# The diagonal 16x16 blocks of a chunk inverted one to a partition, with four DMAs through DRAM

## The chip, the cores and the metric

One Trainium2 chip, eight cores, the same program on each core with its own inputs, no exchange between cores. The metric is the device time in microseconds (us) of the slowest core. The profile is one execution, taken on the slowest core (core 0).

## The reference

One layer of a network over 1024 tokens of width 1024 and 256 context tokens, with three branches: latent attention, a short convolution and an RWKV-7 recurrence in both directions. The change lies in the recurrence:

```python
def step(S, inp):
    r_t, w_t, k_t, v_t, kk_t, a_t = inp
    s_kk = jnp.einsum('bhvk,bhk->bhv', S, kk_t)
    S = S * w_t[:, :, None, :] - s_kk[..., None] * (kk_t * a_t)[:, :, None, :] + v_t[..., None] * k_t[:, :, None, :]
    y = jnp.einsum('bhvk,bhk->bhv', S, r_t) if emit else None
    return S, y
```

It has 8 heads of 64x64 state. A chunked form computes it for 128 tokens at once: the influence of the tokens of a chunk on each other is a strictly triangular 128x128 matrix N for each head, and what is needed is X = (I - N)^-1 (up to the sign kept in N).

## The kernel before

Every core runs the whole recurrence for the chunks it needs, and then the rest of the layer for its own 128 tokens. The phases are start, project, recurrence, settle, attention, gate_branches and merge_out, one after the other with a barrier between them. Only recurrence does other work after the change (start builds one constant tile in another way).

recurrence goes over 13 chunks (STEPS), each of 128 tokens and 8 heads. Heads are handled in two groups of four (s = 0, 1). A software pipeline runs with v from -2 to 13. In iteration v:

- chunk v+2 is prepared ("made"): the gates on ScalarE (Scalar.gates, exps), the cumulated decay on VectorE (Vector.cumulate, L900 to L903), centring and operands on GpSimd (Pool.centre, operands, L1026 to L1042) and VectorE (Vector.operands, L912 and L913).
- chunk v+1 gets its matrix and its diagonal blocks ("blocked"): TensorE makes the scores (Tensor.scores, L620), VectorE copies the strict triangle into nt (Vector.scores, L921) and GpSimd cuts out the eight 16x16 diagonal blocks of each head with a mask (Pool.cut, L1003). VectorE then packs them by a reduce (L930), adds the identity (L933) and inverts them row by row (substitute: a shuffle L939, a multiply L940, an add L942, for each of 15 rows), all blocks of the 128 partitions at once, 8 heads wide. GpSimd spreads the result into a 128x128 block diagonal matrix (Pool.spread_blocks, L1013), and TensorE transposes it (x1_turn, L701).
- chunk v ("here") goes through two levels that join 16x16 inverses to 32x32 and those to 64x64: level_w (L708), a predicated copy on VectorE (Vector.level, L950), level_x (L722, L725).
- chunk v-1 ("solved") is applied to the state: rhs, solve, add and ends on TensorE, z and state on VectorE, decays on GpSimd.

Each engine has one hand-written order, and an instruction waits for nothing but semaphores and its place in that order. Three orders matter here.

TensorE in iteration v: scores(v+1), level_w(v, 1), up(v+2), rhs(v-1), level_x(v, 1), keys(v+1), solve and level_w(v, 2), add, turns, solve, level_x(v, 2), ends(v-1), turns, (outs), x1_turn(v+1). So x1_turn(v+1) stands ahead of scores(v+2).

VectorE in iteration v: z(v-1), scores(v+1), level(v, 1), blocks(v+1), three rows, cumulate(v+2), nine rows, level(v, 2), three rows, blocks_done, operands(v+2), state(v-1), rows(v+3).

SyncE (the queue SP) in recurrence: eleven loads of weights of 512 KB for a side product (SIDE, L1061), each from the fourth on waiting for a product on TensorE (side_mm), then one load of 2048 KB (L1064) and one of 512 KB (L1066) near chunk 10. TensorE computes five side products at v = -2, three at v = -1 behind up, and three at v = -1 behind keys.

nt is doubled by chunk (nt[v % 2]); x_block, block and row are single.

Of the kernel before, what the change touches and what calls it, by code (L numbers as in the profile page):

```python
# [12 lines left out]
P = 128  # L13
# [241 lines left out]
BLOCK = 16  # L255
LEVELS = range(4, 6)


def make_masks(nc, keep, work, link):
# [30 lines left out]
    for b in range(blocks):  # L290
        link(nc.gpsimd.affine_select(out=keep.block_ident[:], in_=keep.block_ident[:], compare_op=ALU.not_equal, fill=1.0,
                                     base=-b * BLOCK, pattern=[[0, HEADS], [-1, BLOCK]], channel_multiplier=1))

# [229 lines left out]

def recurrence(nc, sem, io, keep, stack):
# [36 lines left out]
    xm, xt, xinv, own_block = ([four(f"{name}{s}") for s in range(2)] for name in ("xm", "xt", "xinv", "own_block"))  # L561
# [5 lines left out]
    block, x_block, row = (sb(f"{name}", [P, HEADS, BLOCK]) for name in ("block", "x_block", "row"))  # L567
# [21 lines left out]
    cut_done, x1t_done, across_done = map(two, ("cut_done", "x1t_done", "across_done"))  # L589
# [294 lines left out]
    class Vector:  # L884
# [30 lines left out]
        def scores(self, v, s):  # L915
            dve = self.eng
            dve.wait_ge(score_mm[s], v + 1)

            wait(dve, w_mm[s], (v - 1) * TOP)
            wait(dve, across_done[s], v - 1)  # L920
            nc.vector.copy_predicated(keep.nt[v % 2][s][:], keep.m_strict[:], front_ps[:, s]).then_inc(masked[s], 1)  # L921

        def blocks(self, v):
# [53 lines left out]
    class Pool:  # L977
# [21 lines left out]
        def cut(self, v, s):  # L999
            pool = self.eng  # L1000
# [52 lines left out]
    with nc.Block() as block_of_engines:  # L1053
        @block_of_engines.sync
        def _(sp):
# [7 lines left out]
            sp.wait_ge(key_done, EMIT)  # L1063
            sp.dma_start(keep.gate_raw, gate_weights(io, 0)).then_inc(gate_in, 16)  # L1064
            sp.wait_ge(wda_done, EMIT)
            sp.dma_start(keep.uv, io["uv"]).then_inc(uv_in, 16)  # L1066
# [97 lines left out]
        def _(dve):  # L1164
# [3 lines left out]
            for b in range(2):  # L1168
                for s in groups:
                    t.link(nc.vector.memset(keep.nt[b][s][:], 0.0))  # L1170
            dve.wait_ge(unit_done, 1)
            for v in range(-2, STEPS + 1):
# [859 lines left out]
```

## Time and profile before

| what | value |
|---|---|
| median of two runs | 1033.98 us (1017.93 and 1050.02) |
| profiled execution | 1019.02 us |
| its span on core 0, first to last instruction | 1017.3 us (cores: 1004.9 to 1017.3) |
| TensorE busy (share of the span) | 873.1 us (86%) |
| VectorE busy | 586.1 us (58%) |
| ScalarE busy | 313.5 us (31%) |
| GpSimd busy | 308.5 us (30%) |
| mean granted TensorE clock, core 0 | 0.917 |

The recurrence takes about 280 to 765 us of the span. A row of the timeline gives the start, the duration, the engine and line, output<-input, and in brackets how long the engine was idle before it and what released it. Durations of groups are means.

### The profile page before, as it was taken

The page shows a single profiled execution, that of the slowest core. Times are in us where ns is not written, and L with a number is a line of the kernel's source. Part 1 is how long each engine was busy: PE and PEld are TensorE (multiplying, and loading weights), DVE is VectorE, ACT ScalarE, POOL GpSimd, SP SyncE. Part 2 cuts the span into 40 slices and gives each one's busy share as a digit, 9 for nine tenths or more (in the row PEclk, how much of TensorE's full clock was granted, in tenths as well). Part 3 has the DMA queues.
Part 4 walks back from the last instruction along what each step waited for, and adds up shares of the span by engine and source line. Part 5 has one row for each costly group of instructions (what it writes and reads, how often), then busy time and mean ns, then how long its engine had stood idle before and what let it go on. Part 6 is the DMA issues. An engine that isn't in the chain of part 4 may idle for free. (4 is left out here: it accounts for less than half of the span.)

```text
span 1017.3 us, 14183 instructions; the slowest of 8 cores (1004.9 to 1017.3 us)
## 1 busy us (share of the span) xinstructions
PE 873.1 (86%) x5508; PEld 689.1 (68%) x5508; DVE 586.1 (58%) x1295; ACT 313.5 (31%) x585; POOL 308.5 (30%) x305
## 2 busy tenths in 40 slices
PE   6958999999877598778877887788989998998996
PEld 1347878888734597678877786787875444768953
DVE  1484467210148899999999999998602701342222
ACT  3542122010013243344334433443423222441001
POOL 5033111111074464556455545564202030000000
PEclk9979999999988788889887998898986999999999
DMA  9901101102351000000000002000004785303950
GB/s 271 313 21 42 42 21 42 34 29 88 93 166 63 0 2 2 1 1 2 2 1 1 1 2 104 1 1 2 2 1 141 224 272 155 135 1 113 331 199 21
DMA packets 16871, 74.78 MB, mean 74 GB/s; under 512 B 1826, under 2 KB 2082, under 8 KB 14500
## 3 DMA queue, kind: packets, MB, share of 16 engines
q1 hardware_dynamic: 16372, 71.90, 21.6%
q10 hardware_dynamic: 432, 1.97, 0.6%
q8 instruction: 44, 0.72, 0.3%
q14 instruction: 23, 0.19, 0.1%
HBM read 71.37 MB, written 2.49 MB: 73 GB/s over the span
## 5 line engine op out<-in xcount | busy, mean ns | idle before, releaser
L725 PE MATMUL turned_ps<-xt,wp 128*128 128x128 f32 x208 | 45.0, 404 | 66.4 <-DVE wp L950 66.4
L940 DVE TENSOR_TENSOR row<-row,block 128x8 f32<-128x8 f32 (+14 forms) x195 | 89.7, 460 | 6.7
L380 PE MATMUL in_ps<-h_hi,in_hi 128*128 128x512 f32 (+1 forms) x312 | 80.6, 367 | 8.7 <-ACT h_hi L504 8.7
L725 PEld LDWEIGHTS turned_ps<-xt,wp 128*128 128x128 f32 x208 | 41.7, 307 | 68.1 <-DVE wp L950 68.0
L457 POOL TENSOR_TENSOR in_lo<-in_raw,in_hi 128x1024 fp32r<-128x1024 f32 x13 | 32.0, 2465 | 175.1 <-ACT in_hi L477 175.1
L380 PE MATMUL in_ps<-h_lo,in_hi 128*128 128x512 f32 (+1 forms) x312 | 79.7, 364 | 2.6 <-DVE h_lo L413 1.4
L380 PE MATMUL in_ps<-h_hi,in_lo 128*128 128x512 f32 (+1 forms) x312 | 79.4, 364 | 0.0
L942 DVE TENSOR_TENSOR x_block<-x_block,row 128x8 f32<-128x8 f32 (+14 forms) x195 | 72.5, 372 | 6.7
L380 PEld LDWEIGHTS in_ps<-h_hi,in_hi 128*128 128x128 f32 x312 | 53.1, 192 | 19.3 <-ACT h_hi L504 10.0
L1013 POOL TENSOR_TENSOR x1t<-x_block,block_mask 128x512 f32<-128x512 f32 x26 | 37.7, 1473 | 91.1 <-DVEq L945 91.1
L802 ACT ACTIVATE th<-front_ps,half_bias 128x128 f32<-128x128 f32 x104 | 28.3, 384 | 116.4 <-PE front_ps L658 116.4
L380 PEld LDWEIGHTS in_ps<-h_lo,in_hi 128*128 128x128 f32 x312 | 52.5, 191 | 14.2 <-DVE h_lo L413 3.5
L380 PEld LDWEIGHTS in_ps<-h_hi,in_lo 128*128 128x128 f32 x312 | 52.8, 192 | 10.0 <-POOL in_lo L457 0.5
L424 DVE COPY rk<-in_ps 128x1280 f32<-128x1280 f32 x10 | 14.9, 1492 | 74.7 <-PE in_ps L380 74.7
L708 PE MATMUL work_ps<-xm,nt 128*128 128x128 f32 x416 | 54.2, 284 | 0.2 <-ACT xm L855 0.2
L708 PEld LDWEIGHTS work_ps<-xm,nt 128*128 128x128 f32 x416 | 49.3, 194 | 3.0 <-ACT xm L855 0.5
L1003 POOL TENSOR_TENSOR own_block<-nt,block_mask 128x512 f32<-128x512 f32 x26 | 32.6, 1274 | 49.7 <-DVE nt L921 49.7
L620 PE MATMUL front_ps<-ar,bk 64*128 64x128 f32 x416 | 45.8, 290 | 2.0 <-DVE bk L913 1.9
L620 PEld LDWEIGHTS front_ps<-ar,bk 64*128 64x128 f32 x416 | 40.8, 192 | 7.6 <-DVE bk L913 3.7
L939 DVE STREAM_SHUFFLE row<-x_block 128x8 f32<-128x8 f32 (+14 forms) x195 | 45.8, 235 | 0.0
L477 ACT ACTIVATE in_hi<-in_raw 128x1024 fp32r<-128x1024 f32 x13 | 13.8, 1060 | 99.2 <-PE in_ps L380 95.1
L858 ACT ACTIVATE xinv<-turned_ps 128x512 f32<-128x512 f32 x26 | 15.5, 598 | 92.4 <-PE turned_ps L725 92.4
(286 smaller groups left out, 1883.8 us busy)
## 6 DMA issues: line engine op xcount, KB each, us to landing
rk<-w_in_dram SPq DMA_DIRECT2D x22, 512.0 KB, 6.2
wm<-wm_dram SPq DMA_DIRECT2D x8, 1024.0 KB, 19.8
in_raw<-w_in_dram SPq DMA_DIRECT2D x16, 512.0 KB, 3.6
rk<-w_merge_dram SPq DMA_DIRECT2D x3, 2048.0 KB, 9.2
gate_raw<-w_merge_dram SPq DMA_DIRECT2D x3, 2048.0 KB, 12.3
br_w<-w_merge_dram SPq DMA_DIRECT2D x6, 1024.0 KB, 15.2
x_in<-x_dram SPq DMA_DIRECT2D x10, 512.0 KB, 22.8
po_w<-w_out_dram SPq DMA_DIRECT2D x1, 4096.0 KB, 15.6
```

The lines of the kernel that those rows point to most:

```text
L380: last = nc.tensor.matmul(out_ps[:, b, a:e], w[:, b, k * P:(k + 1) * P], h[:, k, a:e], start=k == 0 and w is w_hi and h is hi, stop=k == K ...
L457: nc.gpsimd.tensor_tensor(w_lo[:, n % 2, :], raw[:, n % RAWS, :], w_hi[:, n % 2, :].bitcast(F32), ALU.subtract).then_inc(w_lo_done, 1)
L620: last = nc.tensor.matmul(front_ps[:, s, p, :], bk[v % 2][feats(s), i, p, :], query[feats(s), p, :], start=True, stop=True)
L708: last = nc.tensor.matmul(work_ps[s][:, p, :], keep.nt[v % 2][s][:, p, :], xm[s][:, p, :], start=True, stop=True)
L725: last = nc.tensor.matmul(turned_ps[s][:, p, :], wp[:, p, :], xt_now[:, p, :], start=True, stop=True)
L802: last = nc.scalar.activation(th[:, m, p, :], front_ps[:, m, p, :], ACT.Tanh, scale=0.5, bias=keep.half_bias[:, i:i + 1])
L858: nc.scalar.activation((xt if n <= TOP else xinv)[s][:], turned_ps[s][:], ACT.Copy).then_inc(xt_done[s], 1)
L939: link(nc.vector.stream_shuffle(row[:, :, j + 1:], x_block[:, :, j + 1:], row_j))
L940: link(nc.vector.tensor_tensor(row[:, :, j + 1:], row[:, :, j + 1:], block[:, :, j:j + 1].broadcast_to([P, HEADS, BLOCK - 1 - j]), ALU.mult))
L942: link(nc.vector.tensor_tensor(x_block[:, :, j + 1:], x_block[:, :, j + 1:], row[:, :, j + 1:], ALU.add))
L1003: nc.gpsimd.tensor_tensor(own_block[s][:], keep.nt[v % 2][s][:], keep.block_mask[:], ALU.mult).then_inc(cut_done[s], 1)
L1013: nc.gpsimd.tensor_tensor(split(x1t[s][:], P // BLOCK), blocks, split(keep.block_mask[:], P // BLOCK), ALU.mult).then_inc(x1t_done[s], 1)
```

## The change

The 64 diagonal blocks of a chunk (8 heads, 8 blocks) are called systems, and each gets a partition of its own. After the strict triangle of both groups stands in nt, SP writes the whole of nt (512 KB) to a DRAM tensor, in runs of 128 elements. A second DMA reads the diagonal blocks back as a tile system of 64 partitions x 16 x 16, in runs of 16 elements (64 bytes): a head's matrix has 128*128 elements and a pitch of 128*128+128, so that from one block to the next is always 16*128+16 elements. VectorE adds the identity into inverse and eliminates column by column with rank-one updates: for j = 1 to 14 a multiply of a column by a row with both broadcast, and an add. SP writes inverse (64 KB) to a second DRAM tensor, 1 KB for each partition, and a fourth DMA reads it back into x_block in the old layout (128 partitions x 8 heads x 16), again in runs of 64 bytes. GpSimd's spread_blocks and all behind it are as before. The cut, the reduce and the shuffles are gone. Seven columns come ahead of level(v, 2) and seven behind it. cumulate now comes ahead of all of them. The identity tile is made by a strided memset.

SP issues these DMAs in a loop over the chunks, behind the eleven side loads. Of each pair the second waits for the first to land. The loads of 2048 KB and 512 KB come behind the DMAs of chunk 9.

```diff
@@ make_masks
     link(nc.gpsimd.memset(keep.block_ident[:], 0.0))
-    for b in range(blocks):
-        link(nc.gpsimd.affine_select(out=keep.block_ident[:], in_=keep.block_ident[:], compare_op=ALU.not_equal, fill=1.0,
-                                     base=-b * BLOCK, pattern=[[0, HEADS], [-1, BLOCK]], channel_multiplier=1))
+    link(nc.gpsimd.memset(flat(keep.block_ident[:])[:, 0::BLOCK + 1], 1.0))
...
+def whole_of(io):
+    return io["whole"][:, 0:P * P].rearrange("h (p t) -> p h t", t=P)
+
+def diagonal_of(io):
+    turn = BLOCK * P + BLOCK
+    return io["whole"].rearrange("h (b x) -> (h b) x", x=turn)[:, 0:BLOCK * P].rearrange("q (i t) -> q i t", t=P)[:, :, 0:BLOCK]
...
@@ Vector
+            wait(dve, whole_sent, 16 * (v - 1))
+            nc.vector.copy_predicated(keep.nt[v % 2][s], keep.m_strict[:], front_ps[:, s]).then_inc(masked[s], 1)
...
-            for s in range(2):
-                dve.wait_ge(cut_done[s], v + 1)
-                wait(dve, x1t_done[s], v)
-                last = nc.vector.reduce_sum(block[:, s * PAIRS:(s + 1) * PAIRS, :],
-                                            own_block[s][:].rearrange("p u (b i) -> p u i b", i=BLOCK), AX.X)
-            link(last)
-            link(nc.vector.tensor_tensor(x_block[:], block[:], keep.block_ident[:], ALU.add))
+            dve.wait_ge(system_in, 16 * (v + 1))
+            wait(dve, inverse_sent, 16 * v)
+            link(nc.vector.tensor_tensor(inverse[:], system[:], keep.block_ident[:], ALU.add))
-        def substitute(self, rows):
+        def eliminate(self, rows):
             for j in rows:
-                row_j = [i - i % BLOCK + j for i in range(32)]
-                link(nc.vector.stream_shuffle(row[:, :, j + 1:], x_block[:, :, j + 1:], row_j))
-                link(nc.vector.tensor_tensor(row[:, :, j + 1:], row[:, :, j + 1:],
-                                             block[:, :, j:j + 1].broadcast_to([P, HEADS, BLOCK - 1 - j]), ALU.mult))
-                link(nc.vector.tensor_tensor(x_block[:, :, j + 1:], x_block[:, :, j + 1:], row[:, :, j + 1:], ALU.add))
+                below, right = slice(0, j), slice(j + 1, BLOCK)
+                shape = [SYSTEMS, j, BLOCK - 1 - j]
+                link(nc.vector.tensor_tensor(outer[:, below, right], inverse[:, below, j:j + 1].broadcast_to(shape),
+                                             system[:, j:j + 1, right].broadcast_to(shape), ALU.mult))
+                link(nc.vector.tensor_tensor(inverse[:, below, right], inverse[:, below, right], outer[:, below, right], ALU.add))
@@ Pool
-        def cut(self, v, s):
-            pool.wait_ge(masked[s], v + 1)
-            wait(pool, block_done, v)
-            nc.gpsimd.tensor_tensor(own_block[s][:], keep.nt[v % 2][s][:], keep.block_mask[:], ALU.mult).then_inc(cut_done[s], 1)
         def spread_blocks(self, v, s):
-            pool.wait_ge(block_done, v + 1)
+            pool.wait_ge(block_in, 16 * (v + 1))
@@ sync, behind the eleven side loads
+            for v in range(STEPS):
+                for s in range(2):
+                    sp.wait_ge(masked[s], v + 1)
+                sp.dma_start(whole_of(io), keep.nt_all[v % 2][:]).then_inc(whole_sent, 16)
+                sp.wait_ge(whole_sent, 16 * (v + 1))
+                sp.dma_start(system[:], diagonal_of(io)).then_inc(system_in, 16)
+                sp.wait_ge(block_done, v + 1)
+                sp.dma_start(io["inverse"].rearrange("h b i j -> (h b) i j"), inverse[:]).then_inc(inverse_sent, 16)
+                sp.wait_ge(inverse_sent, 16 * (v + 1))
+                for s in range(2):
+                    wait(sp, x1t_done[s], v)
+                sp.dma_start(x_block[:], io["inverse"].rearrange("h b i j -> (b i) h j")).then_inc(block_in, 16)
+                if v == EMIT - 2:
+                    sp.wait_ge(key_done, EMIT)
+                    sp.dma_start(keep.gate_raw, gate_weights(io, 0)).then_inc(gate_in, 16)
+                    sp.wait_ge(wda_done, EMIT)
+                    sp.dma_start(keep.uv, io["uv"]).then_inc(uv_in, 16)
...
@@ vector, iteration v
                 if here:
                     for s in groups:
                         t.level(v, s, 1)
-                if blocked:
-                    t.blocks(v + 1)
-                    t.substitute(range(14, 11, -1))
                 if made:
                     t.cumulate(v + 2)
                 if blocked:
-                    t.substitute(range(11, 2, -1))
+                    t.begin(v + 1)
+                    t.eliminate(range(1, BLOCK // 2))
                 if here:
                     for s in groups:
                         t.level(v, s, 2)
                 if blocked:
-                    t.substitute(range(2, -1, -1))
+                    t.eliminate(range(BLOCK // 2, BLOCK - 1))
                     t.blocks_done()
@@ gpsimd, iteration v
-                if blocked:
-                    for s in groups:
-                        t.cut(v + 1, s)
@@ scratch
+    io["whole"] = nc.dram_tensor("whole_scratch", (HEADS, STEP_OF_HEAD), F32).ap()
+    io["inverse"] = nc.dram_tensor("inverse_scratch", (HEADS, BLOCKS, BLOCK, BLOCK), F32).ap()
```

## Rows read from the trace of the kernel before

**Rows 1.** The page, part 2: busy tenths of 40 slices of 25 us.
```profile
DVE  1484467210148899999999999998602701342222
```

**Rows 2.** Waits, 330 to 760 us: who waited for whom, total us, times, longest.
```profile
POOL x1t L1013 <- DVEq L945: 85.2, 12, 7.8
PE turned_ps L725 <- DVE wp L950: 66.4, 11, 10.8
```

**Rows 3.** Timeline of GpSimd: spread_blocks of chunks 0, 11 and 12.
```profile
324.96 2.92 POOL L1013 TENSOR_TENSOR x1t<-x_block,block_mask 128x512 f32<-128x512 f32 x2 [5.96 <-DVEq L945]
...
693.78 2.94 POOL L1013 TENSOR_TENSOR x1t<-x_block,block_mask 128x512 f32<-128x512 f32 x2 [6.35 <-DVEq L945]
723.13 2.48 POOL L1013 TENSOR_TENSOR x1t<-x_block,block_mask 128x512 f32<-128x512 f32 x2 [7.76 <-DVEq L945]
```

**Rows 4.** Groups of instructions, 330 to 760 us: count, busy us, mean ns.
```profile
L940 DVE TENSOR_TENSOR row<-row,block 128x8 f32<-128x8 f32 (+4 forms) x180 | 82.6, 459 | 6.2
L942 DVE TENSOR_TENSOR x_block<-x_block,row 128x8 f32<-128x8 f32 (+4 forms) x180 | 67.0, 372 | 6.2
L939 DVE STREAM_SHUFFLE row<-x_block 128x8 f32<-128x8 f32 (+4 forms) x180 | 42.2, 235 | 0.0
L930 DVE TENSOR_REDUCE block<-own_block 128x64 f32<-128x512 f32 x24 | 23.6, 1025 | 0.0
```

**Rows 5.** Timeline, chunk 5's iteration: TensorE from scores to solve, the mask, the gates.
```profile
459.83 1.69 PE L620 MATMUL front_ps<-ar,bk 64*128 64x128 f32 x16
...
461.94 1.34 DVE L921 COPY_PREDICATED nt<-m_strict,front_ps 128x512 f32<-128x512 uint8 x2
...
465.60 2.18 ACT L802 ACTIVATE th<-front_ps,half_bias 128x128 f32<-128x128 f32 x8 [5.05 <-PE front_ps L658]
...
474.46 2.05 PE L708 MATMUL work_ps<-xm,nt 128*128 128x128 f32 x16
...
478.53 1.14 PE L753 MATMUL solve_ps<-p,xinv 64*64 64x64 f32 x16
```

**Rows 6.** Timeline, the same iteration: GpSimd's centring beside VectorE's rows.
```profile
471.49 1.04 POOL L1026 TENSOR_TENSOR cum<-cum,mid 128x512 f32<-128x512 f32 x1 [3.63 <-DVE mid L903]
471.55 1.03 DVE L940 TENSOR_TENSOR row<-row,block 128x32 f32<-128x32 f32 x1
...
472.61 0.19 DVE L942 TENSOR_TENSOR x_block<-x_block,row 128x32 f32<-128x32 f32 x1
...
480.12 1.27 POOL L1042 TENSOR_TENSOR bk<-rk,g_e 128x512 f32<-128x512 f32 x1
```

**Rows 7.** Timeline, first iterations: TensorE after 5.53 us of idleness.
```profile
326.27 1.12 PE L701 MATMUL work_ps<-ident,x1t 128*128 128x128 f32 x4 [5.53 <-POOL x1t L1013]
...
328.98 3.09 PE L620 MATMUL front_ps<-ar,bk 64*128 64x128 f32 x16
...
332.00 2.92 PE L708 MATMUL work_ps<-xm,nt 128*128 128x128 f32 x16
332.11 0.73 DVE L921 COPY_PREDICATED nt<-m_strict,front_ps 128x512 f32<-128x512 uint8 x1 [0.29 <-PE front_ps L620]
```

**Rows 8.** Stretches: busy time of PE, PEld, DVE, ACT, POOL; then PEclk, DMA share, GB/s.
```profile
480.00:485.10 5.10, 0.00 (x0) 0.00 (x0) 4.62 (x19) 0.30 (x1) 1.31 (x2) 0.90 0.00 0
485.20:489.00 3.80, 3.80 (x18) 3.80 (x19) 3.20 (x14) 0.62 (x2) 0.42 (x1) 0.50 0.00 0
```

**Rows 9.** DMA issues: count, KB of each, median us from issue to landing.
```profile
in_raw<-w_in_dram SPq DMA_DIRECT2D x16, 512.0 KB, 3.6
...
out_dram<-po_res SPq DMA_DIRECT2D x2, 256.0 KB, 2.0
cols<-cols_dram SPq DMA_DIRECT2D x1, 120.0 KB, 2.9
```

**Rows 10.** Timeline of SyncE and VectorE: last side loads, and chunk 0's mask.
```profile
299.46 1.39 DVE L921 COPY_PREDICATED nt<-m_strict,front_ps 128x512 f32<-128x512 uint8 x2
...
309.22 2.04 SPq L1061 DMA_DIRECT2D tok<-w_in_dram  x2
```

More of the change, by code:

```diff
@@ L255 @@
 BLOCK = 16
+BLOCKS = P // BLOCK
+SYSTEMS = HEADS * BLOCKS
+STEP_OF_HEAD = P * P + P
 LEVELS = range(4, 6)
@@ L560, in recurrence @@
     tok = [sb(f"tok{b}", [P, 3, PAIRS, P]) for b in range(3)]
-    xm, xt, xinv, own_block = ([four(f"{name}{s}") for s in range(2)] for name in ("xm", "xt", "xinv", "own_block"))
+    xm, xt, xinv = ([four(f"{name}{s}") for s in range(2)] for name in ("xm", "xt", "xinv"))
     x1t = [four(f"x1t{s}") for s in range(2)]
@@ L566, in recurrence @@
     across = [sb(f"across{s}", [P, PAIRS, P // 2]) for s in range(2)]
-    block, x_block, row = (sb(f"{name}", [P, HEADS, BLOCK]) for name in ("block", "x_block", "row"))
+    x_block = sb("x_block", [P, HEADS, BLOCK])
+    system, inverse, outer = (sb(name, [SYSTEMS, BLOCK, BLOCK]) for name in ("system", "inverse", "outer"))
     kept = [[four(f"kept{b}{s}") for s in range(2)] for b in range(2)]
@@ L588, in recurrence @@
     score_mm, masked, kept_mm, raw_done, kept_done = map(two, ("score_mm", "masked", "kept_mm", "raw_done", "kept_done"))
-    cut_done, x1t_done, across_done = map(two, ("cut_done", "x1t_done", "across_done"))
+    x1t_done, across_done = map(two, ("x1t_done", "across_done"))
+    whole_sent, system_in, inverse_sent, block_in = map(one, ("whole_sent", "system_in", "inverse_sent", "block_in"))
     x_mm, x_done, w_mm, w_done, xt_mm, xt_done = map(two, ("x_mm", "x_done", "w_mm", "w_done", "xt_mm", "xt_done"))
@@ L920, in scores, with begin @@
             wait(dve, across_done[s], v - 1)
-            nc.vector.copy_predicated(keep.nt[v % 2][s][:], keep.m_strict[:], front_ps[:, s]).then_inc(masked[s], 1)
-        def blocks(self, v):
+            wait(dve, whole_sent, 16 * (v - 1))
+            nc.vector.copy_predicated(keep.nt[v % 2][s], keep.m_strict[:], front_ps[:, s]).then_inc(masked[s], 1)
+        def begin(self, v):
             dve, link = self.eng, self.link
-            for s in range(2):
-                dve.wait_ge(cut_done[s], v + 1)
-                wait(dve, x1t_done[s], v)
-                last = nc.vector.reduce_sum(block[:, s * PAIRS:(s + 1) * PAIRS, :],
-                                            own_block[s][:].rearrange("p u (b i) -> p u i b", i=BLOCK), AX.X)
-            link(last)
-            link(nc.vector.tensor_tensor(x_block[:], block[:], keep.block_ident[:], ALU.add))
-        def substitute(self, rows):
+            dve.wait_ge(system_in, 16 * (v + 1))
+            wait(dve, inverse_sent, 16 * v)
+            link(nc.vector.tensor_tensor(inverse[:], system[:], keep.block_ident[:], ALU.add))
+        def eliminate(self, rows):
             link = self.link
             for j in rows:
-                row_j = [i - i % BLOCK + j for i in range(32)]
-                link(nc.vector.stream_shuffle(row[:, :, j + 1:], x_block[:, :, j + 1:], row_j))
-                link(nc.vector.tensor_tensor(row[:, :, j + 1:], row[:, :, j + 1:],
-                                             block[:, :, j:j + 1].broadcast_to([P, HEADS, BLOCK - 1 - j]), ALU.mult))
-                link(nc.vector.tensor_tensor(x_block[:, :, j + 1:], x_block[:, :, j + 1:], row[:, :, j + 1:], ALU.add))
+                below, right = slice(0, j), slice(j + 1, BLOCK)
[3 more added lines that the diff above has]
+                link(nc.vector.tensor_tensor(inverse[:, below, right], inverse[:, below, right], outer[:, below, right], ALU.add))
         def blocks_done(self):
@@ L997, in outs @@
             last.then_inc(kept_done[s], 1)
-        def cut(self, v, s):
-            pool = self.eng
-            pool.wait_ge(masked[s], v + 1)
-            wait(pool, block_done, v)
-            nc.gpsimd.tensor_tensor(own_block[s][:], keep.nt[v % 2][s][:], keep.block_mask[:], ALU.mult).then_inc(cut_done[s], 1)
         def spread_blocks(self, v, s):
             pool = self.eng
-            pool.wait_ge(block_done, v + 1)
+            pool.wait_ge(block_in, 16 * (v + 1))
             wait(pool, xt_mm[s], (v - 1) * TOP + 1)
@@ L1061, in _ @@
                 sp.dma_start(side_w[n % len(side_w)], src).then_inc(side_in[n % len(side_w)], 16)
[L1063 to L1066, printed above, removed]
+            for v in range(STEPS):
[15 more added lines that the diff above has]
+                    sp.dma_start(keep.uv, io["uv"]).then_inc(uv_in, 16)
             sp.wait_ge(gate_in, 16)
@@ L1169, in _ @@
                 for s in groups:
-                    t.link(nc.vector.memset(keep.nt[b][s][:], 0.0))
+                    t.link(nc.vector.memset(keep.nt[b][s], 0.0))
             dve.wait_ge(unit_done, 1)
@@ L1869, in phases @@
         keep.m_level = [sb(f"m_level{j}", [P, PAIRS, P], U8) for j in LEVELS]
-        keep.block_mask, keep.block_ident = sb("block_mask", [P, PAIRS, P]), sb("block_ident", [P, HEADS, BLOCK])
+        keep.block_mask, keep.block_ident = sb("block_mask", [P, PAIRS, P]), sb("block_ident", [SYSTEMS, BLOCK, BLOCK])
         keep.r = sb("r", [P, PAIRS, OWN])
@@ L1899, in phases @@
             keep.state = sb("state", [P, 3, PAIRS, P])
-            keep.nt = [[sb(f"nt{b}{s}", [P, PAIRS, P]) for s in range(2)] for b in range(2)]
+            keep.nt_all = [sb(f"nt{b}", [P, HEADS, P]) for b in range(2)]
+            keep.nt = [[keep.nt_all[b][:, s * PAIRS:(s + 1) * PAIRS, :] for s in range(2)] for b in range(2)]
             keep.wp = [[sb(f"wp{s}{j}", [P, PAIRS, P]) for j in LEVELS] for s in range(2)]
```

## The prediction

> **What bounds the kernel now.** I read the page's slices first, then the waits, and then one iteration of the timeline. In the recurrence VectorE is busy to nine tenths in 15 slices on end [rows 1]. The waits agree: GpSimd's spreading of the inverted blocks and TensorE's second level wait for VectorE, 85.2 and 66.4 us in total [rows 2]. So one chunk costs what VectorE has to do for it. From chunk 0 to chunk 11 that is (693.78 - 324.96)/11 = 33.5 us a chunk, and 29.35 us for the last [rows 3]. The shuffles, multiplies and adds take (82.6 + 67.0 + 42.2)/12 = 16.0 us of it, the reduces 23.6/12 = 2.0 us [rows 4]. TensorE is second and not far behind. From the start of scores at 459.83 to the end of level_w(v, 2) at 476.51 it works nearly without a gap, 16.7 us, and on to 479.67 [rows 5]; then it idles for 5 us [rows 8].
>
> **What the change removes and adds on VectorE.** It removes the 18.0 us above with some 2 us of gaps. It adds one small add and 28 multiplies and adds on 14 to 56 elements a partition. A small one takes 0.19 us where GpSimd leaves it alone, and the next instruction starts 0.24 us behind its start [rows 6], so 28 x 0.24 = 6.7 us. Beside GpSimd it is longer: the multiply at 471.55 takes 1.03 us, to the end of GpSimd's instruction of 471.49 [rows 6]. That is why L940 and L942 have means of 0.459 and 0.372 us [rows 4]; against about 0.22 us the excess is 15 x (0.24 + 0.15) = 5.9 us a chunk. The Trainium skill, SBUF — State Buffer, "SBUF: two separate sides", calls the ports that both engines use an exclusive lock, held for the whole instruction; the trace agrees (1.03 against 0.19 us). GpSimd's centring and operands last from 471.49 to 481.39. In the new order they start near 12 us behind scores: the gates end at 467.78 [rows 5], 8.0 us behind scores, or 10.3 us with the low clock of below, and cumulate follows. The updates start at 13.7 us, so they lie beside most of this work, with a pause for level. I take 3.5 us of stalls; the bounds are 0 and 5.9.
>
> VectorE thus has about 10 us less to do. It stops being the bound. What takes its place is a chain, because every step of a chunk now waits for the one before: scores, mask, two DMAs, elimination, two DMAs, spread, x1_turn, and behind it in TensorE's order the scores of the next chunk.
>
> **The DMAs.** A store of 256 KB lands 2.0 us after issue and a load of 512 KB in large pieces takes 3.6 us [rows 9]. No row shows 1024 small pieces, 64 for each of 16 queues. The lower bound is that a piece costs nothing beyond its bytes: 3.6 us for the whole matrix, 2.0 us for each DMA of 64 KB. The upper is from the load of cols, 128 pieces of 960 bytes, 8 for each queue, in 2.9 us [rows 9]: (2.9 - 2.0)/8 = 0.11 us a piece, so 64 pieces make 9.0 us. That load had its bytes and the first large loads beside it, so I take a third, 0.036 us for a piece of 64 bytes and 0.047 us for one of 512: 5.0 us for whole, 4.3 us each for system and x_block, 2.1 us for inverse. The mask starts 0.04 us after the scores' end [rows 7]; I take 0.1 us for each hand-over, three a leg. The first leg is 5.0 + 4.3 + 0.3 = 9.6 us, the second 2.1 + 4.3 + 0.3 = 6.7 us. VectorE's cumulate lies beside the first leg, its operands and state beside the second. These hide nothing of it.
>
> **TensorE's clock.** After 5.1 us of idleness the granted clock is 0.50, which is 1.2 of 2.4 GHz [rows 8]. After 5.53 us in the first iterations scores takes 3.09 us instead of 1.69, level_w 2.92 instead of 2.05 [rows 5, 7]. Today this falls on level_x(v, 2). In the new order TensorE has its work for level 2 in time and idles ahead of x1_turn: it ends level_w(v, 2) at 16.7 + 2.3 = 19.0 us behind scores, 3.2 us of adds and solves and some 5 us of level_x, ends and turns follow, and the first half of x1t comes at 33.2 us. It idles nearly 6 us, so the low clock falls on x1_turn, scores and level_w.
>
> **The sum for a chunk**, from the start of scores to the next: scores cold 3.1 and the second mask copy 0.7; first leg 9.6; add 0.3; updates 6.7; stalls 3.5; two level copies 1.3 (VectorE's half is done at about 19 us, as level_w is, so no more wait); second leg 6.7; GpSimd's two spreads, 1.3 each without VectorE beside them, 2.6; the rest of x1_turn 0.9 [rows 7]. That is 35.4 us against 33.5: 1.9 x 11 = +21 us. The last chunk has no gates beside it and no stalls: 31.9 against 29.35, +2.5 us.
>
> **The first chunk.** Its mask is done at 300.85 us, but SP stands in the side loads and issues the last behind 309.22 + 2.04 = 311.3 us [rows 10], since TensorE must first use up eight of them. All of these stand ahead of whole on SP. Then 1 us for the 512 KB ahead in the queues, 9.6 + 0.3 + 6.7 + 6.7 us: spreading starts at 335.6 instead of 324.96, +10.7 us.
>
> **At nothing:** GpSimd's cuts (it waits 85.2 us for VectorE's queue [rows 2]; without this cover they would give 2.5 us a chunk back); the eight selects of the identity tile in start, long ahead of their use; the two large loads behind chunk 9's x_block. These 2.5 MB take about 10 us, and from that issue to the next whole pass 4.3 + 2.6 + 0.9 + 3.8 = 11.6 us; if they last longer, the rest is added once, at most 4 us.
>
> **Result:** 1019.0 + 21 + 2.5 + 10.7 = 1053 us. The sum stands on the profiled execution of 1019.02 us; it agrees with the lower of the two runs, 1017.93, and the median of 1033.98 lies halfway to a run of 1050.02. About 2% is what a measurement can tell from no change, and I count it from 1019.
>
> **The rivals.**
> *Small pieces are dear.* At 0.07 us a piece the legs are 13.6 and 8.9 us, a chunk 38.5 us (centring is then over before the updates, so fewer stalls), and with 9 us on the last chunk and 17 us on the first the time is 1100 us; at the bound of 0.11 us it is near 1190. For it: 64 bytes are the smallest pieces in the kernel. Against it: nothing but the loads beside cols. 0.22.
>
> *Small pieces are free.* Legs of 5.9 and 4.3 us. The first leg then hides behind TensorE's 19.0 us, and a chunk is 19.0 + 1.3 + 3.4 + 1.0 + 4.3 + 2.6 + 0.9 = 32.5 us: -11 us, with +5 on the first chunk, 1013 us, no change. For it: the bytes are few. 0.18. The Trainium skill, DMA: Bandwidth & Descriptors, "Measured", has a floor of 0.67 us for 64 packets on top of a fixed 2.0 us; by it system and x_block would be 2.7 us each, nearer to this case than to my 4.3; no row here shows such a DMA.
>
> *Free, and TensorE stays warm.* The other side. If the second leg is at most 4.3 us, the idleness ahead of x1_turn sinks to 3.8 us or less, which no row shows to bring the clock down. Then a chunk is 32.5 - 2.6 = 29.9 us, and the time 1019 - 40 + 5 = 984 us. It decides for faster from 31.2 us a chunk down. 0.12.
>
> *The forecast,* 0.48, has its own range of 1030 to 1075, an eighth of it below 1039.
>
> **How the numbers follow.** Slower by over 2%: 0.22 + 0.42 = 0.64. Within 2%: 0.18 + 0.06 = 0.24. Faster: 0.12. The range from 1005 to 1120 leaves out the warm case and the dear half of the dear one, about 2 in 10.
>
> **What would show it.** VectorE's share of the recurrence falls from nine tenths to six or seven, and its longest waits are for system. DMA issues show whole near 5.0 us, system and x_block near 4.3, inverse near 2.1. The starts of L1013's successor are 35 us apart, the first near 336 us. Scores have a granted clock of 0.50. If system and x_block land within 3 us, the forecast falls to the free cases; above 6 us, to the dear one. If TensorE's idleness ahead of x1_turn leaves the clock at 1.0, the cold terms (2.3 + 0.3 us) fall out.

## The result, and the profile after

The changed kernel takes 1053.86 us (median of 11 runs) where the kernel before takes 1019.99 (median of 10). The ratio is 1.033, with an interval of 1.030 to 1.036: slower by 3.3%. The rows of after are of core 7, the slowest there. The numbered rows of before are of core 0, the slowest then; the last three lines of the table have core 7 on both sides. Some executions have the cores of one die at a lower granted clock and last longer, whatever the kernel, which raises some ratios (those of experiments 1, 2, 4 and 9 above all), so shorter runs and the us a chunk in the mean of the profiled execution's eight cores stand beside them.

| | before | after |
|---|---|---|
| median, us | 1019.99 | 1053.86 |
| span of the profiled execution, us (slowest core: 0, then 7) | 1017.3 | 1047.9 |
| the same, mean of the eight cores | 1010.8 | 1041.7 |
| us a chunk, chunk 0 to 11, mean of the eight cores | 33.6 | 36.0 |
| chunk 0 to chunk 11, first spread to first spread, us a chunk (core 7) | 33.5 | 36.2 |
| chunk 11 to 12, us (core 7) | 29.6 | 29.2 |
| first spread of chunk 0, us (core 7) | 324.84 | 333.18 |

The page, parts 1, 2 and 5:

```profile
PE 891.1 (85%) x5508; PEld 703.1 (67%) x5508; DVE 486.7 (46%) x853; ACT 313.9 (30%) x585; POOL 273.8 (26%) x272
...
DVE  1494466111133745775686577468430610333222
...
L950 DVE TENSOR_TENSOR outer<-inverse,system 64x14 f32<-64x14 f32 (+6 forms) x182 | 84.0, 461 | 5.8
...
L952 DVE TENSOR_TENSOR inverse<-inverse,outer 64x14 f32<-64x14 f32 (+6 forms) x182 | 64.1, 352 | 6.3
```

VectorE's digits in the recurrence are now 4 to 8 instead of nines [rows 1]. On core 7 it was busy for 363.2 us from the first spread to the last, and is for 274.4 us now, a quarter less. The kernel is slower all the same, so VectorE no longer sets the pace. The two updates have means of 461 and 352 ns, though the largest of them takes 0.19 to 0.21 us where it is alone (below).

Timeline of GpSimd in the changed kernel, first spread of chunks 0, 11 and 12, against [rows 3]:

```profile
333.18 1.26 POOL L1017 TENSOR_TENSOR x1t<-x_block,block_mask 128x512 f32<-128x512 f32 x1 [12.80 <-DMA x_block<-inverse_scratch]
731.73 1.30 POOL L1017 TENSOR_TENSOR x1t<-x_block,block_mask 128x512 f32<-128x512 f32 x1 [7.14 <-DMA x_block<-inverse_scratch]
760.89 1.26 POOL L1017 TENSOR_TENSOR x1t<-x_block,block_mask 128x512 f32<-128x512 f32 x1 [9.91 <-DMA x_block<-inverse_scratch]
```

(731.73 - 333.18) / 11 = 36.2 us a chunk. The same instruction waited for VectorE before, and waits for a DMA now. The waits from 330 to 780 us, which answer to [rows 2]:

```profile
POOL cum L1030 <- DVE mid L916: 125.6, 11, 14.0
POOL x1t L1017 <- DMA x_block<-inverse_scratch: 121.0, 13, 13.1
...
PE work_ps L714 <- POOL x1t L1017: 74.5, 19, 12.2
DVE nt L935 <- PE front_ps L633: 69.9, 24, 8.4
...
DVE ell L913 <- ACT th L815: 37.6, 11, 3.8
...
DVE inverse L942 <- DMA system<-whole_scratch: 4.6, 1, 4.6
```

Read as a ring: VectorE's mask waits for TensorE's scores, GpSimd's spread for x_block, TensorE's x1_turn for the spread, and scores stand behind x1_turn. System is hardly waited for: 4.6 us, once, in the last chunk, which has no gates beside it, and 11.5 us in the first, ahead of this stretch. In the eleven between nobody waits for it. DMA issues, with [rows 9]:

```profile
whole_scratch<-nt SPq DMA_DIRECT2D x13, 512.0 KB, 3.2
...
system<-whole_scratch SPq DMA_DIRECT2D x13, 64.0 KB, 2.8
inverse_scratch<-inverse SPq DMA_DIRECT2D x13, 64.0 KB, 2.0
x_block<-inverse_scratch SPq DMA_DIRECT2D x13, 64.0 KB, 2.2
```

All four are cheap. One chunk in the timeline shows where its time goes instead (TensorE's scores of chunk 4, VectorE's start of the inversion, and its updates beside GpSimd's centring):

```profile
443.31 3.10 PE L633 MATMUL front_ps<-ar,bk 64*128 64x128 f32 x16
...
450.46 0.61 SPq L1072 DMA_DIRECT2D system<-whole_scratch  x1
...
454.33 0.43 DVE L913 TENSOR_SCALAR ell<-th 128x512 f32<-128x512 f32 x1 [3.45 <-ACT th L815]
...
456.20 0.41 DVE L942 TENSOR_TENSOR inverse<-system,block_ident 64x256 f32<-64x256 f32 x1
...
456.37 1.14 POOL L1030 TENSOR_TENSOR cum<-cum,mid 128x512 f32<-128x512 f32 x1 [11.61 <-DVE mid L916]
...
456.64 0.89 DVE L950 TENSOR_TENSOR outer<-inverse,system 64x14 f32<-64x14 f32 x1
...
457.57 0.17 DVE L952 TENSOR_TENSOR inverse<-inverse,outer 64x14 f32<-64x14 f32 x1
457.59 1.29 POOL L1031 TENSOR_TENSOR exc<-cum,ell 128x512 f32<-128x512 f32 x1
457.77 1.15 DVE L950 TENSOR_TENSOR outer<-inverse,system 64x26 f32<-64x26 f32 x1
...
466.83 1.33 DVE L960 COPY_PREDICATED wp<-m_level,work_ps 128x512 f32<-128x512 uint8 x2
...
468.06 0.19 DVE L950 TENSOR_TENSOR outer<-inverse,system 64x56 f32<-64x56 f32 x1
...
471.29 0.47 SPq L1074 DMA_DIRECT2D inverse_scratch<-inverse  x1
...
473.26 0.36 SPq L1078 DMA_DIRECT2D x_block<-inverse_scratch  x1
...
475.49 2.47 POOL L1017 TENSOR_TENSOR x1t<-x_block,block_mask 128x512 f32<-128x512 f32 x2 [8.76 <-DMA x_block<-inverse_scratch]
...
476.79 2.33 PE L714 MATMUL work_ps<-ident,x1t 128*128 128x128 f32 x8 [4.91 <-POOL x1t L1017]
```

Three things are to be seen. First, system lands by 450.46 + 2.8 = 453.3 us, but VectorE is in cumulate until 456.2: the add L942 has no wait, so 2.9 us of the first leg cost nothing. Second, the 14 updates ahead of level 2 last from 456.64 to 466.83, 10.2 us. A multiply of 14 elements takes 0.89 us and ends when GpSimd's centring has ended; the next one takes 1.15 us beside GpSimd's next instruction. VectorE gets in hardly more than one update beside each long GpSimd instruction. Third, the 14 after level 2 need only 3.15 us; GpSimd is idle then. The Trainium skill, SBUF — State Buffer, "SBUF: two separate sides", has the engine that starts first keep the ports that VectorE and GpSimd share for its whole instruction. The trace agrees, with 0.89 us for a multiply that takes 0.17 where it is free.

Busy time of PE, PEld, DVE, ACT and POOL by stretch (then the granted clock), the two halves of the updates, the idleness ahead of x1_turn, and x1_turn to the end of the next level_w:

```profile
456.60:466.80 10.20, 9.59 (x104) 8.79 (x102) 9.72 (x15) 6.84 (x12) 9.31 (x9) 1.00 0.01 2
468.00:471.30 3.30, 3.30 (x32) 3.30 (x32) 2.75 (x15) 1.80 (x4) 0.00 (x0) 1.00 0.00 0
471.85:476.75 4.90, 0.04 (x1) 0.00 (x0) 3.30 (x6) 0.60 (x1) 1.26 (x2) 0.75 0.20 27
476.80:484.50 7.70, 7.60 (x35) 6.65 (x36) 1.76 (x3) 1.19 (x2) 3.70 (x4) 0.50 0.08 24
```

GpSimd is busy for 9.31 of the 10.20 us of the slow half, and for none of the fast one. After TensorE's 4.9 idle us the granted clock is 0.50, 1.2 of 2.4 GHz. The scores of 443.31, behind as long an idleness, take 3.10 us instead of 1.69 [rows 5].

### The profile page after: what moved, and what is told of

Its sections match the earlier page's. It is cut to its first block and busy times, and to the rows that moved or that the text cites. A ratio compares the mean times of both kernels' runs of the same rounds, so it can differ in the third digit from the quotient of the medians.

```text
span 1047.9 us, 13751 instructions; the slowest of 8 cores (1033.0 to 1047.9 us)
## 1 busy us (share of the span) xinstructions
PE 891.1 (85%) x5508; PEld 703.1 (67%) x5508; DVE 486.7 (46%) x853; ACT 313.9 (30%) x585; POOL 273.8 (26%) x272
## 5 line engine op out<-in xcount | busy, mean ns | idle before, releaser
L714 PE MATMUL work_ps<-ident,x1t 128*128 128x128 f32 x104 | 27.4, 417 | 75.0 <-POOL x1t L1017 74.5
L950 DVE TENSOR_TENSOR outer<-inverse,system 64x14 f32<-64x14 f32 (+6 forms) x182 | 84.0, 461 | 5.8
L714 PEld LDWEIGHTS work_ps<-ident,x1t 128*128 128x128 f32 x104 | 17.7, 208 | 82.6 <-POOL x1t L1017 82.4
L721 PE MATMUL work_ps<-xm,nt 128*128 128x128 f32 x416 | 69.3, 334 | 0.2 <-ACT xm L868 0.2
L952 DVE TENSOR_TENSOR inverse<-inverse,outer 64x14 f32<-64x14 f32 (+6 forms) x182 | 64.1, 352 | 6.3
L633 PE MATMUL front_ps<-ar,bk 64*128 64x128 f32 x416 | 61.7, 358 | 2.5 <-DVE bk L926 2.5
L633 PEld LDWEIGHTS front_ps<-ar,bk 64*128 64x128 f32 x416 | 55.4, 252 | 9.7 <-issue 4.8
L868 ACT ACTIVATE xm<-work_ps 128x512 f32<-128x512 f32 x52 | 31.1, 600 | 92.8 <-PE work_ps L714 85.0
L960 DVE COPY_PREDICATED wp<-m_level,work_ps 128x512 f32<-128x512 uint8 x52 | 36.6, 726 | 32.5 <-PE work_ps L721 32.0
L935 DVE COPY_PREDICATED nt<-m_strict,front_ps 128x512 f32<-128x512 uint8 x26 | 18.9, 726 | 70.4 <-PE front_ps L633 70.3
```

The costliest lines, as they stand in the source:

```text
L633: last = nc.tensor.matmul(front_ps[:, s, p, :], bk[v % 2][feats(s), i, p, :], query[feats(s), p, :], start=True, stop=True)
L714: last = nc.tensor.transpose(work_ps[s][:, p, :], x1t[s][:, p, :], keep.ident[:])
L721: last = nc.tensor.matmul(work_ps[s][:, p, :], keep.nt[v % 2][s][:, p, :], xm[s][:, p, :], start=True, stop=True)
L868: nc.scalar.activation(xm[s][:], work_ps[s][:], ACT.Copy).then_inc(x_done[s], 1)
L950: link(nc.vector.tensor_tensor(outer[:, below, right], inverse[:, below, j:j + 1].broadcast_to(shape), system[:, j:j + 1, right].broadcast ...
L952: link(nc.vector.tensor_tensor(inverse[:, below, right], inverse[:, below, right], outer[:, below, right], ALU.add))
```

## The experiments

My theory after the traces: the second leg (inverse, x_block) is on the chain in full, the first is mostly hidden behind gates and cumulate, and what costs is the updates' stalls behind GpSimd. The rival was the forecast's own account: both legs in full, few stalls.

**1. The last DMA twice.** SyncE loads x_block a second time behind the first.

```diff
+ sp.dma_start(x_block[:], io["inverse"]....).then_inc(x_first, 16)
+ sp.wait_ge(x_first, 16 * (v + 1))
  sp.dma_start(x_block[:], io["inverse"]....).then_inc(block_in, 16)
```

> The DMA that reads the inverted blocks back into x_block is done twice, one after the other, on the changed kernel. It takes 2.2 us in its trace. Theory (the second leg, from the last update to GpSimd's spread, lies on the chain of every chunk): +2.2 us and a hand-over for each of 13 chunks, about +31 us, ratio to the kernel before near 1.063. Rival (the DMAs hide beside TensorE and VectorE, and only the slower updates count): the chunk stays at 36.2 us and the ratio at 1.033.

Ratio 1.062, interval 1.054 to 1.070; its two shorter runs, 1074.79 and 1076.41 us, make 1.055 alone. A chunk takes 37.8 us in the mean instead of 36.0. So 1.8 of the added 2.2 us come through: the second leg is on the chain, if not quite in full.

**2. The second DMA twice.** The same with system.

```diff
+ sp.dma_start(system[:], diagonal_of(io)).then_inc(system_first, 16)
+ sp.wait_ge(system_first, 16 * (v + 1))
  sp.dma_start(system[:], diagonal_of(io)).then_inc(system_in, 16)
```

> The DMA that reads the diagonal blocks is done twice, one after the other, on the changed kernel (2.8 us each). The forecast had the first leg on the chain of every chunk: +2.9 x 13 = +38 us, ratio 1.070. Theory now: VectorE cannot begin the updates before cumulate, which waits for the gates, and system lands 2.9 us before that (450.46 + 2.8 against 456.20), so the extra DMA costs nothing in the middle chunks and 3 us each on the first and the last: +6 us, ratio 1.039, and L942 has some idleness ahead of it in most chunks.

Ratio 1.047, interval 1.039 to 1.056; the two shorter runs, 1059.84 and 1060.81 us, make 1.040, against the 1.039 that my theory gave and the 1.070 of the forecast. A chunk takes 36.6 us in the mean, 0.5 more than in the changed kernel, where x_block's doubling adds 1.8, although this DMA is the longer one (2.8 against 2.2 us). The first spread comes 2.1 us later. The first leg has cover, if a little less than I gave it.

**3. GpSimd's instructions beside the updates narrow.** Four of its seven long instructions in centring and operands work on 8 of 128 columns, which leaves out part of the computation.

```diff
- nc.gpsimd.tensor_tensor(g_e[:], th[:, 1], half_ka, ALU.mult)
+ nc.gpsimd.tensor_tensor(g_e[:, :, few], th[:, 1, :, few], half_ka, ALU.mult)   # few = slice(0, 8)
...
```

> On the changed kernel, four of GpSimd's seven long instructions beside the updates (two of centring, two of operands, all of g_e and the K half of bk) work on 8 columns of 128 instead of all. Part of the computation is left out by this. Theory (the updates are slowed by GpSimd's instructions, 6.8 us a chunk, one update for each of them): the seven updates pairs ahead of level 2 take about 6 us instead of 10.2, VectorE then waits for TensorE's level_w at 19.7 us behind scores instead of 23.5, and a chunk is 3.5 us shorter: about -38 us, ratio 0.995. Rival (the forecast: stalls of 3.5 us, the rest of the chunk is DMAs): at most half of the stalls go, 2 us a chunk, about -22 us, ratio 1.011.

Ratio 0.995, interval 0.990 to 0.999: 3.8 points below the changed kernel. Its timeline, where the updates meet one wide and two narrow instructions of GpSimd:

```profile
445.57 1.28 POOL L1031 TENSOR_TENSOR exc<-cum,ell 128x512 f32<-128x512 f32 x1
445.75 1.14 DVE L950 TENSOR_TENSOR outer<-inverse,system 64x26 f32<-64x26 f32 x1
...
446.93 0.28 POOL L1033 TENSOR_TENSOR g_e<-th,half_ka 128x32 f32<-128x32 f32 x1
447.13 0.19 DVE L950 TENSOR_TENSOR outer<-inverse,system 64x36 f32<-64x36 f32 x1
447.29 0.24 POOL L1034 TENSOR_TENSOR g_e<-g_e,rest_ka 128x32 f32<-128x32 f32 x1
447.36 0.22 DVE L952 TENSOR_TENSOR inverse<-inverse,outer 64x36 f32<-64x36 f32 x1
...
459.59 2.97 POOL L1017 TENSOR_TENSOR x1t<-x_block,block_mask 128x512 f32<-128x512 f32 x2 [6.91 <-DMA x_block<-inverse_scratch]
```

The update beside the wide one takes 1.14 us, those beside the narrow ones 0.19 and 0.22. On core 2 a chunk is (692.69 - 330.98) / 11 = 32.9 us, 3.4 below core 2 of the changed kernel; in the mean it is 32.4 instead of 36.0. Narrow instructions also shorten GpSimd's own work, but that isn't what the chunk waits for: GpSimd stands idle for 6.91 us ahead of the spread. The 14 updates ahead of level 2 last from 444.62 to 450.17, 5.6 us instead of 10.2, and the second leg is as long as before.

**4. TensorE kept at work.** 32 transposes of the identity tile stand ahead of x1_turn.

```diff
+ for i in range(32): nc.tensor.transpose(work_ps[0][:, i % PAIRS, :], keep.ident[:], keep.ident[:])
  t.x1_turn(v + 1, s)
```

> On the changed kernel, TensorE turns the identity 32 times into a bank that is free, ahead of x1_turn, some 4.3 us of work in the 4.9 us in which it idles. If the low clock after this idleness costs 2.3 us on scores and level_w and 0.3 us on x1_turn in each chunk, as the forecast had it, these come back: a chunk is 2.5 us shorter, about -30 us, ratio 1.003, and the mean granted clock rises from 0.904 to 0.93 or more. Rival (the low clock is hidden, since VectorE's updates end the wait anyway): the updates begin behind the gates, which follow scores and level_w, so it should not be hidden; if it is, the ratio stays at 1.033.

Ratio 1.022, interval 1.013 to 1.030: a third of the expected 3 points came. The profiled execution, of 1032.21 us, shows more. A chunk takes 34.0 us in the mean, 2.1 of the expected 2.5 us less, and the mean span is 20.4 us shorter where 30 was expected; 6.2 us were lost behind the last spread, and why isn't known. TensorE, core 1:

```profile
489.52 3.40 PE L744 MATMUL turned_ps<-xt,wp 128*128 128x128 f32 x16 [1.42 <-DVE wp L966]
...
501.00 1.71 PE L633 MATMUL front_ps<-ar,bk 64*128 64x128 f32 x16
...
522.00 2.05 PE L744 MATMUL turned_ps<-xt,wp 128*128 128x128 f32 x16 [1.41 <-DVE wp L966]
```

Scores at 501.00 is at the high clock, 1.71 us. But level_x of level 2 takes 3.40 us in one chunk, at a granted clock of 0.57, and 2.05 in the next, at 1.00, behind the same short idleness of 1.4 us. The low clock moved in some chunks rather than vanished: chunks of 32 and of 35 us both occur. What decides between them isn't settled.

**5. Chunk 0's DMAs ahead of the last side loads.**

```diff
- for n, ... in enumerate(SIDE): ...        # all, then the chunks
+ for n in range(8): side(n)
+ there(0)                                  # whole and system of chunk 0
+ for n in range(8, len(SIDE)): side(n)
```

> On the changed kernel, SP writes and reads back chunk 0's blocks after the eighth side load instead of after the eleventh. Its mask stands near 301 us, but SP issues the DMA at 312.4 us today. The forecast gave 10.7 us to this wait, the trace of the changed kernel shows the first spread 8.3 us later than before (333.2 against 324.8). If SP's order is what costs this: whole near 301, system landed near 307, VectorE begins behind cumulate near 309, the spread near 325: -8 us, ratio 1.025. If VectorE's own work sets it (the cumulate and the updates beside GpSimd), less than 3 us come back, ratio above 1.030.

Ratio 1.025, interval 1.022 to 1.028, as expected. On core 6, its slowest, SyncE issues chunk 0's whole at 301.81 us (312.38 on core 7 of the changed kernel). Its next DMA is issued 3.2 us later instead of 6.7, now that the last side loads come behind it.

**6. The elimination early.** All 28 updates stand ahead of cumulate and level 2; GpSimd spreads behind its centring and ahead of its operands; ScalarE's exponentials come later.

```diff
- if made: t.cumulate(v + 2)
  if blocked:
      t.begin(v + 1)
-     t.eliminate(range(1, BLOCK // 2))
+     t.eliminate(range(1, BLOCK - 1))
+     t.blocks_done()
+ if made: t.cumulate(v + 2)
  if here: t.level(v, s, 2)
- if blocked:
-     t.eliminate(range(BLOCK // 2, BLOCK - 1))
-     t.blocks_done()
```

> The changed kernel in another order: VectorE makes all 14 columns as soon as system has landed, ahead of cumulate and of level 2; GpSimd spreads the blocks ahead of its selects and operands; ScalarE's exps come behind its second solve. Theory (the updates do not need to lie beside GpSimd's centring, and both DMA legs can lie beside TensorE's work): no update has GpSimd beside it, the blocks are back at about 20 us behind scores, TensorE no longer idles ahead of x1_turn and keeps its high clock; a chunk is 28 to 29 us instead of 36.2, -85 to -90 us, ratio 0.945. Rival (the gates, centring, exps and operands are one chain and start 8 us later than today, so the next scores wait for them): a chunk near 32 us, ratio 0.99.

Ratio 0.997, interval 0.995 to 0.999. Far better than the changed kernel, but not the hoped-for 0.945: the rival was right.

**7. Both of these,** 5 and 6 together.

> Both of the last two edits: all columns early, and chunk 0's DMAs ahead of the last three side loads. Theory: the 8 us of the first chunk come on top of the new order, ratio 0.937 where the new order alone gives 0.945. If the new order alone is limited by something else, the two still differ by 8 us.

Ratio 0.984, interval 0.981 to 0.987: 1.6% faster than the kernel before, less than the 2% of a clear verdict, but with the whole interval below 1. First and last of the 28 updates of a chunk, and the waits from 310 to 760 us, core 4:

```profile
456.08 0.17 DVE L950 TENSOR_TENSOR outer<-inverse,system 64x14 f32<-64x14 f32 x1
...
462.24 0.17 DVE L952 TENSOR_TENSOR inverse<-inverse,outer 64x14 f32<-64x14 f32 x1
```

```profile
POOL cum L1030 <- DVE mid L916: 177.6, 12, 21.6
...
DVE inverse L942 <- DMA system<-whole_scratch: 61.3, 12, 12.8
DVE ell L925 <- ACT decay L831: 59.1, 12, 6.0
ACT inv L827 <- POOL g_e L1033: 39.5, 11, 10.7
...
PE front_ps L633 <- POOL ar L1040: 26.9, 10, 4.4
```

The 28 updates take 6.3 us with not one stalled, against 13.3 us (10.19 + 3.15): GpSimd is idle from 451.96 to 464.70. The change is no loss any more. GpSimd waits for x_block only once; VectorE now does wait for system. A second chain stands in its place: cumulate, centring, exponentials, operands, each waiting for the one before, and scores for the last of them. The rest of the expected gain of 6% stayed there. One wait could still be had: SyncE issues the two large loads 2.2 us ahead of chunk 10's whole here, which then takes 11.1 us instead of 3.2, and that chunk lasts 39.6 us (core 4). No run moves them.

**8. The kernel before in this order.** The old layout with all its columns ahead of cumulate and level 2.

> The kernel before, with its own blocks of 128 partitions and shuffles, in the same new order (all fifteen rows ahead of cumulate, spread ahead of selects and operands, exps late). It tells what of the gain is the order and what the layout through DRAM. Theory: VectorE stays the bound, but its rows lose the 5.9 us of stalls a chunk and wait some 2 us for GpSimd's cuts: 33.5 - 4 = 29.5 us a chunk, -45 to -50 us, ratio 0.955, a little slower than the new order with the DMAs. Rival (the layout is what matters, and the row updates of the old one are too long to be moved): ratio above 0.98.

Ratio 1.016, interval 1.013 to 1.020: a miss by 6 points and of sign. A chunk takes (705.95 - 322.86) / 11 = 34.8 us on core 3. Cumulate starts right behind substitute's last row, and the next scores wait for the last link of the second chain:

```profile
453.99 0.43 DVE L900 TENSOR_SCALAR ell<-th 128x512 f32<-128x512 f32 x1 [0.25 <-DVE x_block L942]
...
466.50 3.06 PE L620 MATMUL front_ps<-ar,bk 64*128 64x128 f32 x16 [2.70 <-POOL ar L1036]
```

From cumulate to scores is 12.5 us here and in experiment 7 (462.66 to 475.18). From scores to cumulate is 453.99 - 432.14 = 21.9 us here and 462.66 - 445.95 = 16.7 there. So the old layout's 45 instructions, moved ahead of cumulate, push the second chain back. The order isn't a gain by itself; with the layout through DRAM it becomes one. In this order the layout is worth 1.016 - 0.997 = 1.9 points, and 3.2 against experiment 7, where chunk 0's DMAs come early too.

**9 and 12. A compromise:** 5, and 7 columns, cumulate, 7 columns, level 2. The second run repeats the first, whose interval reached to both sides of 1.

> The changed kernel with chunk 0's DMAs early and VectorE's order alone changed: seven columns, cumulate, seven columns, then level 2; ScalarE and GpSimd keep their orders. It tells whether all columns must come ahead of cumulate. Theory: the first seven columns (3.7 us) run free of GpSimd, the second seven lie beside the centring and are slowed by about 2.5 us; the blocks are back some 5 us later than with all columns early, but the operands of the next chunk 3 us earlier, so the next scores start at about the same time: a chunk of 30 to 31 us, ratio 0.985 as with all columns early. Rival (only free updates help): a chunk near 34 us, ratio 1.00 or above.

> The kernel of e9 once more, since its interval reached to both sides of 1. Its spreads came 35.0 us apart, (713.65 - 328.40) / 11, against 36.2 in the changed kernel and 35.0 in e5's place by sum: with the first chunk's gain of e5 (0.7 per cent) the ratio is 1.013. If the middle of the chunk were worth what splitting the columns was meant for, it would be 0.985.

First 1.013, interval 0.997 to 1.028, inconclusive; then 1.014, interval 1.010 to 1.018. Of the hoped-for 0.985 it fell short: splitting brings 1.1 points over experiment 5 and is worse than putting all the updates early. In the trace (core 7 of run 12) TensorE waits 39.9 us for VectorE's level copies, 18.9 in the changed kernel; that it is this wait alone is not shown.

**10 and 11. The queries' operand early.** Experiment 7, with `ar` ahead of the selects on GpSimd, and `rows` ahead of begin on VectorE.

```diff
  t.spread_blocks(v + 1, s)
+ if made: t.queries(v + 2)        # ar, taken out of operands
  ...                              # selects
```

> The order with all columns early and chunk 0's DMAs early (ratio 0.984), with two more edits: GpSimd makes ar for the next scores right behind the spread and ahead of the selects, and VectorE makes wda (rows) while it waits for system instead of ahead of the next mask. In the trace of the kernel without these, TensorE waits 26.9 us for ar in 10 chunks, and the mask of the chunks with state copies starts 2 to 3 us behind the end of scores. Theory: 1.4 us a chunk from ar and about 1 us from rows, 25 us in all, ratio 0.960. Rival (TensorE's clock, not the waits, sets the chunk): less than 10 us, ratio 0.975 or above.

It has no ratio. Its profiled execution took 995.74 us, where the expected 0.960 would have been some 979: the theory of 25 us was too high. The same kernel again, on another chip:

> The kernel of e10 once more, against the kernel before on another chip, since the first comparison gave no ratio. Its profiled execution had a span of 994.0 us and chunks of 31.5 us, (669.11 - 322.21) / 11 by its spreads; e7, the same order without the operand issued ahead of the selects, had 31.9 a chunk and a ratio of 0.984. 0.4 us a chunk is 4 to 5 us over the run: ratio 0.979 expected. If the queries' operand does not count because TensorE then waits for VectorE instead, the ratio is that of e7, 0.984.

Ratio 0.977, interval 0.973 to 0.981: the best version, 1.9 to 2.7% faster than the kernel before. Core 3 has (669.24 - 321.52) / 11 = 31.6 us a chunk. Scores' wait for `ar` is gone, and TensorE waits for `bk` of VectorE instead:

```profile
PE front_ps L633 <- DVE bk L926: 16.4, 11, 1.6
```

Its interval just meets that of experiment 7, so the last step from 0.984 is likely and not certain.

## Why the prediction was right, and where its steps were not

The time, the sign and the reason given in one sentence (VectorE stops being the bound, a chain of waits takes its place) came as forecast: 1053 us said, 1053.86 measured. That the figure fits to 1 us is luck. Two terms of a chunk were missed by several us each, in opposite directions, and so were the parts of the whole. In the mean of the eight cores the first spread came 7.3 us later (10.7 forecast), the 11 chunks took 27.1 us more (21), the last 0.3 more (2.5), and the work behind the last spread 3.9 less (0): 30.9 us, where the forecast adds 34. A chunk, step by step, on core 7:

| from scores to scores, us | forecast | measured |
|---|---|---|
| scores to the first add | 3.1 + 0.7 + 9.6 = 13.4 | 456.20 - 443.31 = 12.9 |
| add | 0.3 | 0.4 |
| 14 updates, with stalls | 3.35 + 3.5 = 6.85 | 466.83 - 456.64 = 10.2 |
| level copies | 1.3 | 1.2 |
| 14 updates | 3.35 | 3.15 |
| second leg | 6.7 | 475.49 - 471.21 = 4.3 |
| spreads, rest of x1_turn | 3.5 | 479.05 - 475.49 = 3.6 |
| sum | 35.4 | 35.7 |

- **VectorE stops being the bound:** right, as its slices and the waits show. But "its longest waits are for system" was wrong: in the recurrence it waits for scores and the gates, 69.9 and 37.6 us, and for system 4.6 (11.5 more in the first chunk).
- **The price of small pieces:** the mis-sized term. I took system and x_block at 4.3 us and whole at 5.0; they measure 2.8, 2.2 and 3.2, and whole's is below even my lower bound of 3.6. The third of the cols row's 0.11 us a piece was too much: against the 2.0 us of the inverse's store, 64 pieces on a queue cost 0.2 us in x_block and 0.8 us in system, an estimate of 0.003 to 0.013 us each instead of 0.036. The Trainium skill, DMA: Bandwidth & Descriptors, has 2.0 us of fixed cost under "Anatomy of one DMA" and 0.67 us for 64 packets under "Measured", both for DMAs that GpSimd issues; their sum, which I had put into a rival, is an estimate of 2.7 us, and the trace has 2.8 and 2.2 for SyncE's.
- **The first leg:** forecast at 9.6 us, all on the path; it is 3.2 + 2.8 = 6.0 us and hand-overs, and VectorE's cumulate outlasts it. The step "VectorE's cumulate lies beside the first leg ... These hide nothing of it" failed. With such cheap DMAs it is gates and cumulate, waiting for TensorE's up behind the cold level_w, that set when the updates start. Only by that was the first row of the table right within 0.5 us, which is luck. Experiment 2 bears it out.
- **The stalls:** forecast at 3.5 us between 0 and 5.9; they are 10.2 - 3.35 = 6.8 us, above my upper bound. That bound was the excess of the 30 multiplies and adds of before; the 14 updates lose more, since nearly every long instruction of GpSimd holds one update for its length. Of the 6.8 us some 3.8 lengthen the chunk: level_w of level 2 ends 463.03 - 443.31 = 19.7 us behind scores, the updates 23.5. Experiment 3 gave 3.6 us a chunk and 3.8 points back, and 7 removed the stalls altogether.
- **The clock:** right. TensorE idles 4.9 us (nearly 6 said), the clock falls to 0.50, scores takes 3.10 us. Experiment 4 gave 2.1 us a chunk back of the 2.6 that the forecast put on it.
- **The first chunk:** 8.3 us on core 7 and 2.0 us on core 0 (324.96 to 327.00) against 10.7. The legs were priced too high, and the wait behind the side load in the queue too low: whole took 6.7 us instead of 3.2, where I gave it 1 us. On core 0 SyncE was done with the side loads earlier and issued whole at 304.88 us instead of 312.38. They stand in front of whole, as said, and experiment 5 got 0.7 points by moving it.
- **The two large loads:** put at nothing, or at most 4 us on the next whole. That whole isn't late. On core 7 it is x_block, issued just ahead of them:

```profile
653.75 0.36 SPq L1078 DMA_DIRECT2D x_block<-inverse_scratch  x1
654.16 0.58 SPq L1081 DMA_DIRECT2D rk<-w_merge_dram  x1
...
660.30 2.47 POOL L1017 TENSOR_TENSOR x1t<-x_block,block_mask 128x512 f32<-128x512 f32 x2 [13.08 <-DMA x_block<-inverse_scratch]
```

  From issue to spread are 6.55 us instead of the 2.3 of the other chunks. These 4.3 us, spread over 11 chunks, bring the sum's 35.7 near core 7's 36.2. It is so on cores 1 and 2 as well (6.6 and 6.9 us), which are the next slowest; on core 5 it is 3.3 us, and on the other four 2.3. So it isn't the order of issue alone, and what decides is open.
- **The last chunk:** -0.5 us on core 7 and +0.3 in the mean against +2.5. The forecast had no stalls there either; its legs were too long.

Against the rivals: pieces were nearly as cheap as in "small pieces are free", which had 1013 us. The prediction had named its own sign for this: "If system and x_block land within 3 us, the forecast falls to the free cases". They did, and the time stayed at the forecast, because that case let the first 14 updates end within TensorE's 19.0 us behind scores, and stalled they ended at 23.5. Its 32.5 us a chunk is what experiment 3 (32.4 in the mean) shows once most stalls are gone. On core 7 a chunk thus came out right because an excess of 2.4 us (second leg) and one of 0.5 us met a shortfall of 3.3 us. A reader should take the chunk's order of steps from it, and not the sizes.

## What to carry to other kernels

Before moving work off a busy engine, list what the other user of its ports does in the new place: 28 tiny VectorE instructions beside seven wide GpSimd ones took twice their own time (13.3 us), and the same 28 put where GpSimd is idle took 6.3. The three DMAs of 64 KB, two of them in 64-byte pieces, took 2.0 to 2.8 us each, where a store of 256 KB took 2.0 [rows 9], so ask what work hides this latency before you count pieces. Undo or move one step of the new order before judging the idea: the same change was 3.3% slower or 2.3% faster by the order of its instructions and DMAs alone.

## What I had not expected of the hardware

- 1024 pieces of 64 bytes, DRAM to on-chip memory, land 2.2 us (x_block) and 2.8 us (system) after issue, near the 2.0 us of a store of the same 64 KB.
- A small load issued 0.4 us ahead of large ones on the same queue can be late: 6.6 to 6.9 us from issue to its reader on three cores, 3.3 on one, and 2.3 as ever on four. That the large loads are the cause is likely; no run takes them away.
- VectorE's updates on 64 partitions are held by GpSimd as those on 128 were: 0.55 to 1.31 us instead of 0.17 to 0.21, nearly one beside each wide instruction.
- Keeping TensorE busy ahead of x1_turn gave the high clock there, and the low clock came at another place in some chunks, behind only 1.4 us of idleness (experiment 4).
